# Eight-core hybrid layer in fp32: which queue loads x of the first three tiles

### What does this kernel compute?

```
mod = silu(c) @ w_ada + b_ada                       # sh1, sc1, gt1, sh2, sc2, gt2: 6 x 1024
h = rmsnorm(x, g_norm1) * (1 + sc1) + sh1
proj = h @ w_in                                     # q, k, v, o, gates, u, vs
C, n, m, h_ml = mlstm_chunkwise(q, k, v, i, f)      # needs k, v and gates of ALL tokens
h_cm = u * (W_s @ layernorm(gelu(vs)) + b_s)        # own chunks of 128
x = x + gt1 * (concat(h_ml * sigmoid(o), h_cm) @ w_out)
x = x + gt2 * ((silu(a) * b) @ w_down)              # a, b = split(h2 @ w_gate_up)
```

### What does the change do?

The five x parts are no longer issued by SyncE but by ScalarE. Parts 0 and 1 are issued at its start, right behind the small parameter load; part p + 2 is issued when part p has landed, ahead of the conversions of part p. SyncE's queue keeps the column blocks and the kvg blocks. Sizes, buffers, semaphores and all computations stay.

```diff
@@ sync engine
             sp.dma_start(c_in[:, :, :], cT).then_inc(sem("c_in"), 16)
             for k in range(KT):
                 load_col(k)
-                part = PART_OF[k]
-                k0, k1 = X_PARTS[part]
-                if k == k0:
-                    if part >= X_SEMS:
-                        sp.wait_ge(*x_in(X_PARTS[part - X_SEMS][0]))
-                    sp.dma_start(xp_both[:, :, k0:k1, :], xT[0:2, :, k0:k1, :].rearrange("t p k e -> p t k e")).then_inc(x_in(k)[0], 16)
-                    sp.dma_start(third[0][:, k0:k1, :], xT[2, :, k0:k1, :]).then_inc(x_in(k)[0], 16)
                 if k >= KW_SEMS:
                     sp.wait_ge(*kw_in(k - KW_SEMS))
                 sp.dma_start(kw_raw[:, k, :], kvg[k]).then_inc(kw_in(k)[0], 16)
@@ scalar engine
+            def load_part(part):
+
+                k0, k1 = X_PARTS[part]
+                act.dma_start(xp_both[:, :, k0:k1, :], xT[0:2, :, k0:k1, :].rearrange("t p k e -> p t k e")).then_inc(x_in(k0)[0], 16)
+                act.dma_start(third[0][:, k0:k1, :], xT[2, :, k0:k1, :]).then_inc(x_in(k0)[0], 16)
+
             act.dma_start(prm[:, :], prm_in).then_inc(sem("prm_in"), 16)
+            for part in range(X_SEMS):
+                load_part(part)
             act.wait_ge(sem("c_in"), 16)
@@
                 k0, k1 = X_PARTS[PART_OF[k]]
                 if k == k0:
                     act.wait_ge(*x_in(k))
+                    if PART_OF[k] + X_SEMS < len(X_PARTS):
+                        load_part(PART_OF[k] + X_SEMS)
                     for t in range(3):
                         x_hi(t, slice(k0, k1))
                 act.wait_ge(*kw_in(k))
```

### What did one profiled run look like?

The page is one execution under the profiler, slowest core; times in us unless marked ns, Lnnn a source line. Parts: engine busy times, 40 slices in busy tenths (PEclk is TensorE's granted clock), DMA queues, the critical chain, the costliest instruction groups (busy, mean ns, idle before and its releaser), DMA issues.

```text
span 502.8 us, 9671 instructions; the slowest of 8 cores (500.8 to 502.8 us)
## 1 busy us (share of the span) xinstructions
PE 490.7 (98%) x3711; PEld 466.3 (93%) x3711; DVE 399.7 (79%) x804; ACT 237.4 (47%) x436; POOL 124.7 (25%) x177
## 2 busy tenths in 40 slices
PE   6999999999999999999999999999999999999993
PEld 5999897799999999999999999999999999999993
DVE  3888976889998757955898885998877777778972
ACT  3555242234243155637446674655554555435540
POOL 4000143425342010013444392312221112001110
PEclk9999999999999999999999999999999999999997
DMA  8974999698886112595426665577567975158903
GB/s 206 326 269 129 316 285 281 204 266 268 280 285 203 43 42 85 171 256 163 145 85 170 188 202 176 159 214 210 173 200 197 350 260 168 38 163 314 304 0 85
DMA packets 30366, 99.06 MB, mean 197 GB/s; under 512 B 4208, under 2 KB 6384, under 8 KB 30320
## 3 DMA queue, kind: packets, MB, share of 16 engines
q1 hardware_dynamic: 24976, 80.94, 51.8%
q0 software_dynamic: 3184, 11.28, 7.6%
q10 hardware_dynamic: 2160, 6.21, 4.0%
HBM read 96.84 MB, written 1.58 MB: 196 GB/s over the span
## 4 chain that ended last, share of the span: by engine, by line
PE 95%; DVE 2%; issue 1%; ACT 1%; DVEq 0%
PE banks L1812 17%; PE banks L1813 16%; PE banks L1814 16%; PE banks L1732 10%; PE banks L1733 10%; PE banks L1734 10%; PE banks L1856 2%; PE banks L1747 2%; PE banks L1748 2%; PE banks L1752 2%; PE banks L1656 1%; PE banks L1652 1%; PE banks L1687 1%; ACT E L869 0%; DVE y_sb L1638 0%
## 5 line engine op out<-in xcount | busy, mean ns | idle before, releaser
L1812 PE MATMUL banks<-h_hi,w_lo 128*128 128x260 f32 (+1 forms) x480 | 136.7, 285 | 0.0
L1813 PE MATMUL banks<-h_lo,w_hi 128*128 128x260 f32 (+1 forms) x480 | 135.4, 282 | 0.0
L1814 PE MATMUL banks<-h_hi,w_hi 128*128 128x260 f32 (+1 forms) x480 | 135.3, 282 | 0.0
L1217 DVE TENSOR_TENSOR w_lo<-raw,w_hi 128x1024 fp32r<-128x1024 f32 (+1 forms) x92 | 111.0, 1208 | 24.7 <-ACT w_hi L847 24.2
L847 ACT ACTIVATE w_hi<-raw 128x1024 fp32r<-128x1024 f32 (+1 forms) x92 | 95.4, 1038 | 64.1 <-PE banks L1814 53.8
L1732 PE MATMUL banks<-kw_hi,xp_lo 128*128 128x512 f32 (+2 forms) x312 | 101.5, 325 | 0.0
L1733 PE MATMUL banks<-kw_lo,xp_hi 128*128 128x512 f32 (+2 forms) x312 | 99.7, 319 | 0.0
L1734 PE MATMUL banks<-kw_hi,xp_hi 128*128 128x512 f32 (+2 forms) x312 | 99.6, 319 | 0.0
L1813 PEld LDWEIGHTS banks<-h_lo,w_hi 128*128 128x128 f32 x480 | 90.6, 189 | 0.0
L1814 PEld LDWEIGHTS banks<-h_hi,w_hi 128*128 128x128 f32 x480 | 90.5, 188 | 0.0
L1812 PEld LDWEIGHTS banks<-h_hi,w_lo 128*128 128x128 f32 x480 | 90.3, 188 | 0.0
(11 more groups left out here) (351 smaller groups left out, 813.0 us busy)
## 6 DMA issues: line engine op xcount, KB each, us to landing
raw<-w_up SPq DMA_DIRECT2D x44, 512.0 KB, 4.4
col_w<-ada_cols SPq DMA_DIRECT2D x43, 512.0 KB, 6.8
x_rows<-xr POOLq DMA_DIRECT2D x16, 512.0 KB, 7.6
raw<-w_in SPq DMA_DIRECT2D x16, 512.0 KB, 4.6
raw<-w_down SPq DMA_DIRECT2D x16, 448.0 KB, 6.2
xp_both<-xT ACTq DMA_DIRECT2D x11, 512.0 KB, 5.1
kw_raw<-kvg SPq DMA_DIRECT2D x8, 516.0 KB, 13.6
raw<-w_out SPq DMA_DIRECT2D x8, 512.0 KB, 3.6
```

What stands on the lines that cost most here:

```text
L1217: tt(w_lo[W_SLOT[r]][:, 0:n, :], raw[r % RAW_SLOTS][:, 0:n, :], w_hi[W_SLOT[r]][:, 0:n, :].bitcast(F32), ALU.subtract).then_inc(sem("lo_do ...
L1812: mm(out, wlo[:, kw, :], xhi[:, kx, :], start=start and n == 0, stop=False)
L1813: mm(out, whi[:, kw, :], xlo[:, kx, :], start=False, stop=False)
L1814: ins = mm(out, whi[:, kw, :], xhi[:, kx, :], start=False, stop=stop and n == len(ks) - 1)
```

### How long did it take before?

| | us |
|---|---|
| median of 3 runs | 504.81 (504.49 to 504.9) |
| the profiled execution's own time | 504.53 |
| its span (slowest core of 8; the others 500.8 to 502.5) | 502.8 |
| TensorE matmul busy | 490.7 (98%), share of the chain that ended last 95% |
| VectorE busy | 399.7 (79%) |
| ScalarE busy | 237.4 (47%) |
| 16 DMA engines | 99.06 MB, mean 197 GB/s |

### Did it help?

The kernel now needs 1.4% more time.

| | before | changed |
|---|---|---|
| median of undisturbed runs, us | 504.8 | 511.9 |
| ratio, 95% interval | | 1.0145 (1.0133 to 1.0157) |
| span of the slowest core in the profiled execution, us | 502.8 | 509.6 |
| TensorE matmul busy, us | 490.7 | 492.7 |

The change makes the kernel slower by 1.45%, about 7 us.

What follows compares the result with a forecast made beforehand. The prediction took TensorE to bound the stage, so only its start and late weights count. It summed 504.8 + 0.1 (start) + 0.6 (third k) = 505.5 us, 8 in 10 between 503.5 and 507.0.

Steps and rivals of the forecast that it cites:

- 0.1 us later at the start: TensorE's start: first kvg piece issued 0.9 us earlier, against up to 0.6 us for part 2 of x; put at +0.1 us.
- 0.6 us later at the third block: TensorE's third k: kvg piece 2, already waited for, comes 1.2 us later, making that k 0.5 to 0.6 us late.
- TensorE bounds the stage: TensorE works without a gap from 12.48 us, so only its start and late weights for later k count.
- x goes ahead, the weights pay: DMA queues: parts 3 and 4 of x, about 1.15 us each, go ahead of kvg pieces 2 and 3.
- the slack: Third k: TensorE took it at 21.21 us, about 0.7 us after the first of three conversions had ended.
- The step on ScalarE: ScalarE's stream: its issues of x fall in its waits for A (1.17 us).
- The other side: Early DMA: engines fill better between 5 and 10 us, first piece lands 1.5 us earlier, 503.3 us; chance of faster 0.3.

### Why was the prediction wrong?

The forecast was 505.5 us, with 0.1 us later at the start and 0.6 us later at the third block of 128 input columns; measured were about 511.9 us, 1.45% slower.

**Main cause.** On a queue of its own, x of the first tiles lands late, because the DMA engines are full in this stage and take the packets of the two queues in turn, one for one. A packet of x is 512 bytes or 1 KB, one of the weights about 4 KB. Between 8 and 17 us the changed kernel moved 614 packets on the queue of x and 652 on that of the columns and weights (564 and 580 without those under 512 bytes), but 0.32 MB against 2.39 MB. Parts 0, 1 and 2 of x were there at 11.51, 17.04 and 23.73 us in place of 6.97, 13.58 and 18.19 (slowest core of either profile), and TensorE, the engine that sets the end, waited 1.90, 1.40 and 2.57 us for what is made from each. On the mean of the eight cores the issues that date these landings come 3.1, 3.9 and 5.5 us later. The Trainium skill says in "DMA: Bandwidth & Descriptors", section "Queues, rings and completion order", that each DMA engine goes round the queue rows that have work, one packet from each, and that a packet is typically some 9 to 17 descriptors. The traces agree in the equal counts above; whether a packet of the profile is such a packet or a single descriptor of it, they do not show. What makes this a cause and not only a count: with part 0 of x cut to two blocks, the same 384 packets with twice the bytes landed at 11.71 us against 11.51, TensorE's waits before the second and the third block went, and the kernel took 508.0 us; with all of x asked for in the first microseconds, part 2 was issued 7.4 us earlier and still landed at 23.08 against 23.73 us. (That kernel took 509.72 us, but for another reason: the many issues held ScalarE until 13.9 us, and TensorE started 2.2 us later still.)

**What was right.** TensorE bounds the stage, and only its start and its waits before later blocks count. The loss is indeed made there: the first product is 2.6 us later, the third block 5.9 us, the eighth 6.5 us, and the mean span 6.1 us (means of the eight cores). The first kvg block (weights of k, v and gates) was indeed issued earlier, at 1.70 us in place of 2.67.

**The step that failed: x goes ahead, the weights pay.** I took x's bytes to move ahead of the weights at the full rate, and priced 192 KB at 0.6 us and each later part at 1.15 us of delay for the weights. It is the other way round: the weights go ahead and x pays. The first and the third kvg block were there at 10.97 and 18.72 us, where ScalarE had waited for them until 11.66 and 19.93; the delay of 0.6 us that made up the sum did not exist. (The reading behind it was a little off too: the third block began at 21.05 us, not 21.21, and its first converted weights were taken up at 20.68, so the slack was under 0.4 us and not 0.7. With the weights early this made no difference.) The term that should have been in the sum is the landing of x itself, which the prediction did not follow. The row was there: a part of x is 384 packets of 512 bytes or 1 KB, and once it shares the engines with 4 KB packets, each of its packets costs a turn.

**The step on ScalarE.** I let its issues fall in a wait for A. They wait for a landing of x, and stand behind it: 11.51 to 12.48, 17.04 to 18.42, 23.73 to 25.20 us. So 1.38 us of the second wait of 1.40 us and 1.47 us of the third of 2.57 us are issue time, in series with the late landing. An estimate from these rows: without the pair the third block would have begun at about 25.4 us, still 4.4 us later than before, so three quarters of its 5.8 us are the landing. At the start the four issues also held the first table load until 3.91 us (before: 1.82), and VectorE began on its first column block at 7.98 in place of 6.18; x landed later still, so this was hidden. Issues do little by themselves: with ten loads of 32 bytes issued by ScalarE at the same places and x left on SyncE's queue, the kernel took 503.93 us, ratio 0.9987 (0.9977 to 0.9997). Those issues were shorter than x's own (0.7 us a pair against 0.9 to 1.6), and x was there in time. So the series term is a companion of the late landing; no run took it away alone.

**A term that nobody had: the clock.** After three waits in a row, with 2.57 us idle before the third block, the granted clock of the slowest core was 0.68 over 25 to 30 us and 0.50 (1.2 GHz) from 28 to 30. That block took 5.84 us (26.89 to 32.73), against 4.22 us before on the same core. This is 1.6 us, on cores 0, 1, 4 and 5 of the eight. The others had three waits too, up to 2.38 us before the third block, and kept the full clock; what decides between them is not shown. Of the 7.45 us by which core 4 was later at the eighth block, 2.98 stood at the start, 0.03 more at the second block, 2.83 more at the third and 1.62 in the clock.

**The other side.** The strongest way to a faster kernel was that x's small packets clog one queue and that two queues fill the engines better. They did not: 248 GB/s between 5 and 10 us after, 252 before.

**What stays open.** The turns are not the whole latency. With parts 0 and 1 back on SyncE's queue, the start was good again (10.1 to 11.4 us), but part 2, issued at 8.78 us as the only part on ScalarE's queue, moved no packet between 9 and 12 us and was there at 21.66; the kernel took 508.15 to 510.05 us, where I had expected at most 505.6. Some 4 us of that are between the issue and the first packet. The full queue beside it is not shown to be the reason: with SyncE's queue held back until x had landed, the DMA engines stood empty from 10 to 12 us (one packet), and a part of x issued at 9.95 us still had its first packet only after 13 us. What the time goes into stays open.

### What carries over to other kernels?

Before moving a load to a second queue, look at the size of its packets beside those of its neighbour: where the DMA engines are full, the share goes by packets, and the load with small ones lands late; here, asking 7.4 us earlier gained 0.65 us. On one queue its place in the order protects it. Where it has to be moved, make its pieces wide (two blocks for one cost 0.2 us of landing time here on the slowest core, 0.5 us on the mean), and keep the next part's issue off the path between a landing and the work that waits for it.

### What did the runs show of the hardware?

- Two queues with work move equal numbers of packets to within 10%, whatever their sizes: 652 to 614 and 574 to 561 packets in 9 us. While the other queue ran dry (54 packets), the queue of x moved 372 packets in one microsecond, against about 70 in turns.
- An issue on a queue with much outstanding costs the issuing engine its own time: the fifth part, asked for behind four others, took 3.56 and 3.21 us of ScalarE, against 0.46 and 0.49 us for the first part.
- ScalarE's first packet of a new part came about 4 us after the issue with SyncE's queue full (8.78 to about 13 us), and 1.9 to 3.7 us after it where the engines were empty at the issue.
- SyncE's last four issues of kvg blocks took 0.33 us each once x had left its queue, against 0.51 to 1.81 us before; its first four took 0.42 to 1.14 us, against 0.43 to 0.71.
